# Reordering VectorE's splits and weight sums in a feed-forward turn of seven products

**Profiler page.** One profiled execution on the slowest core, in us unless ns is written; L12 is line 12 of the kernel. 1 busy time (PEld: TensorE's weight loads), 2 busy tenths in 40 slices (PEclk: granted clock), 3 DMA queues, 4 the chain that ended last, 5 costly groups with the idle time before them and its releaser, 6 DMA issues.

```text
span 1170.6 us, 17919 instructions
## 1 busy us (share of the span) xinstructions
PE 1162.6 (99%) x6742; PEld 1016.9 (87%) x6742; DVE 997.5 (85%) x1166; ACT 760.4 (65%) x972; POOL 148.5 (13%) x147
## 2 busy tenths in 40 slices
PE   9999999999999999999999999999999999999997
PEld 8888889889989888888888888889987898888886
DVE  6789997875657599999989999997786676999997
ACT  7676766753457567777566777654676556767763
POOL 1000121520142010110010101010012121111000
PEclk9999999999999999999999999999999999999999
DMA  9968985454445457999755999847623435689991
GB/s 318 335 196 228 276 250 181 146 182 141 143 144 181 144 180 208 264 265 279 227 192 175 260 274 257 260 143 212 215 93 125 143 111 164 217 246 271 271 262 59
DMA packets 171207, 241.05 MB, mean 206 GB/s; under 512 B 15632, under 2 KB 139920, under 8 KB 171024
## 3 DMA queue, kind: packets, MB, share of 16 engines
q1 hardware_dynamic: 163664, 213.30, 56.2%
q0 software_dynamic: 7344, 26.74, 11.8%
q10 hardware_dynamic: 144, 0.26, 0.1%
HBM read 213.02 MB, written 1.05 MB: 183 GB/s over the span
## 4 chain that ended last, share of the span: by engine, by line
PE 99%; DMA 0%; DVE 0%; POOL 0%; issue 0%; POOLq 0%; ACT 0%; DVEq 0%
PE ps L2320 31%; PE ps L2327 16%; PE ps L2299 15%; PE ps L2300 14%; PE ps L2301 14%; PE ps L2402 1%; PE ps L2589 1%; PE ps L3053 1%; PE ps L2909 1%; PE ps L3076 0%; PE ps L2597 0%; PE ps L3014 0%; DMA arena<-in_first 0%; PE ps L3011 0%; PE ps L2470 0%; PE ps L2661 0%
## 5 line engine op out<-in xcount | busy, mean ns | idle before, releaser
L2320 PE MATMUL ps<-hT,w_parts 128*128 128x512 f32 x1568 | 374.9, 391 | 0.7 <-DVE hT L1418 0.7
L2320 PEld LDWEIGHTS ps<-hT,w_parts 128*128 128x128 f32 x1568 | 290.0, 188 | 59.0 <-DVE w_parts L1445 0.8
L1376 DVE TENSOR_TENSOR w_parts<-raw,w_parts 128x2048 fp32r<-128x2048 f32 x82 | 189.1, 2315 | 55.0 <-ACT w_parts L758 54.9
L758 ACT ACTIVATE w_parts<-raw 128x2048 fp32r<-128x2048 f32 x85 | 162.4, 1921 | 73.4 <-PE ps L2301 70.4
L2327 PEld LDWEIGHTS ps<-hT,w_parts 128*128 128x128 f32 x1568 | 201.4, 191 | 8.0 <-DVE w_parts L1452 0.2
L2327 PE MATMUL ps<-hT,w_parts 128*128 128x256 f32 x1568 | 204.1, 283 | 0.0
L898 ACT ACTIVATE w_parts<-raw 128x2048 fp32r<-128x2048 f32 x78 | 148.8, 1908 | 0.5 <-DMA raw<-in_ffn_w_gate 0.5
L1600 DVE TENSOR_TENSOR w_parts<-raw,w_parts 128x2048 fp32r<-128x2048 f32 x60 | 137.1, 2285 | 0.4 <-ACT w_parts L898 0.4
L2254 POOL DMA_DIRECT2D xn<-arena x50 | 43.4, 868 | 494.1 <-ACT arena L909 494.1
L2299 PE MATMUL ps<-w_parts,hT 128*128 128x512 f32 (+1 forms) x240 | 91.0, 379 | 0.0
L2301 PE MATMUL ps<-w_parts,hT 128*128 128x512 f32 (+1 forms) x240 | 90.1, 375 | 0.0
(11 more groups left out here) (368 smaller groups left out, 2190.2 us busy)
## 6 DMA issues: line engine op xcount, KB each, us to landing
raw<-in_ffn_w_down SPq DMA_DIRECT2D x44, 1024.0 KB, 6.5
raw<-in_ffn_w_gate SPq DMA_DIRECT2D x43, 1024.0 KB, 5.5
raw<-in_ffn_w_up SPq DMA_DIRECT2D x43, 1024.0 KB, 7.8
xn<-arena POOLq DMA_DIRECT2D x50, 512.0 KB, 6.7
raw<-in_xattn_wkv SPq DMA_DIRECT2D x16, 1024.0 KB, 5.4
raw<-in_even_w_in SPq DMA_DIRECT2D x13, 1024.0 KB, 5.1
raw<-in_xattn_wq SPq DMA_DIRECT2D x8, 1024.0 KB, 5.4
raw<-in_xattn_wo SPq DMA_DIRECT2D x8, 1024.0 KB, 5.6
```

Source lines behind the costliest of these rows:

```text
L758: ins = nc.scalar.activation(hi, src, ACT.Copy)
L1376: ins = V.tensor_tensor(lo, src, hi.bitcast(F32), ALU.subtract)
L2320: mm(ps[:, bank0 + m, :], cols(w_hi, n, k, CW, m * P, (m + 1) * P), hT[:, k, :, :].rearrange("p a c -> p (a c)"), start=k == 0, stop=False)
```

**Timings so far.**

| what | before |
|---|---|
| time, median of 3 (lowest to highest) | 1173.37 us (1172.48 to 1173.82) |
| time of the profiled execution, and its span | 1172.38 us, 1170.6 us |
| TensorE busy | 1162.6 us (99%) |
| chain that ended last | TensorE 99% |
| TensorE idle ahead of its work, whole span | 0.9 us and 0.7 us, both in the first microseconds |
| VectorE busy; within 610 to 768 us, most of the third feed-forward network's turns | 997.5 us (85%); 154.32 of 158.00 us |
| ScalarE busy | 760.4 us (65%) |
| granted TensorE clock | 0.999 of full |

**Computes.**

```python
def swiglu(h, w_gate, w_up, w_down):
    return (jax.nn.silu(h @ w_gate) * (h @ w_up)) @ w_down

for layer in range(DEPTH):                       # DEPTH = 2
    h = rmsnorm(x, norm_w[layer, 0])
    x = x + 0.5 * swiglu(h, ffn_w_gate[layer, 0], ffn_w_up[layer, 0], ffn_w_down[layer, 0])
    ...                                          # mixer and cross attention
    h = rmsnorm(x, norm_w[layer, 3])
    x = x + 0.5 * swiglu(h, ffn_w_gate[layer, 1], ffn_w_up[layer, 1], ffn_w_down[layer, 1])
return rmsnorm(x, final_norm_w)
```

**Patch.** In `turn_mixed`, VectorE splits the up chunk of the next turn right behind the sums of the hidden blocks, ahead of the four weight sums. These now follow each other without other work between them, and the low part of the forms comes behind the fourth. The wait for the raw down weights thereby stands behind the split. No instruction is added or taken away, and no other engine's program is changed.

```diff
                     gu_sums(i)
+                    split(base + 3 + RING)
                     n, m = base + 4 + RING, (base + 4) % RING
                     dve.wait_ge(raw_in[m], (j - 1) * 16 + landed(n))
                     dve.wait_ge(lo_done, j * 3 + (base + 2))
                     w_sum(i, 0, Mixed.w_sums[:, 0, :], slot[:, 2, :], slot[:, 0, :], ALU.add)
                     dve.wait_ge(w_summed, i * 4 + (w_sums_at(f, 0) + 1))
                     w_sum(i, 1, slot[:, 0, :], slot[:, 1, :], slot[:, 0, :], ALU.subtract)
-                    split(base + 3 + RING)
                     w_sum(i, 2, Mixed.w_sums[:, 1, :], slot[:, 2, :], slot[:, 0, :], ALU.subtract)
+                    w_sum(i, 3, Mixed.w_sums[:, 2, :], slot[:, 3, :], Mixed.w_sums[:, 1, :], ALU.subtract)
                     forms_low(j)
-                    w_sum(i, 3, Mixed.w_sums[:, 2, :], slot[:, 3, :], Mixed.w_sums[:, 1, :], ALU.subtract)
                     dve.wait_ge(hi_done, (j - 1) * 3 + (n + 1))
```

**Outcome.** New time over old: 1.0047, so close to no change.

The changed kernel took 1178.40 us (median; 1176.56 to 1180.06), the one before 1172.92 us (1171.99 to 1174.19) in the same comparison: 1.0047 times as long, 95% interval 1.0037 to 1.0057. The profiled execution has a span of 1176.6 us (1170.6 before) at a granted clock of 0.998.

The account below looks back on a forecast made before the run. TensorE, busy for 99% of the span, was taken to set the time. VectorE's 1.0 us once plus nine turns of 0.05 us fit within 2.3 us of room, so 0 us change: 1173.4 us, range 1172.0 to 1175.2.

Parts of the forecast that it names:

- No instruction is added; two pauses are, of 0.11 us each: VectorE's four weight sums: following each other, they lengthen its turn by about 0.22 us to 15.95 us, 0.05 us over TensorE's.
- VectorE has 2.3 us of room, of which 1.0 us once and nine turns of 0.05 us take 1.5 us: VectorE's gate sum ends at 730.86, TensorE's seven products start behind 733.15; that room was to cover all added delay.
- The gate sum is the last thing that TensorE wants of VectorE: In a mixed turn, TensorE's seven products want VectorE's gate sum last, so 2.3 us of room there counts.
- The turn of the third network holds for all: VectorE's turn, read once as 15.73 us against TensorE's 15.90 us, was used for the whole kernel.
- The split asks for ScalarE's high part 1.0 us too early, once: VectorE's split wants it at 720.57, it ends at 721.59: 1.0 us of waiting once, staying as lag without repeating.
- Earlier release and later want of loads free nobody: Up slot released earlier, raw down weights wanted later: neither frees anything that holds TensorE up, so 0 us.
- The way to the slower side that the prediction named: VectorE turns of 16.05 us, only 1 us of room in some networks: TensorE waits 2 to 4 us; slower had 0.11.

**Why the prediction of no change was wrong.**

The main cause: the change takes two independent instructions (the split of the up chunk and the low part of the forms) from between VectorE's weight sums, each of which waits for the sum before it. Each of the two steps grows from 0.60 or 0.61 to 0.72 or 0.73 us, and VectorE's turn in the second and third network grows from 15.73 to 15.97 us. TensorE's turn is 15.89 us. So VectorE falls behind through a network where it used to pull ahead, and TensorE waits, mostly at the network's end. With the two sums made independent (by reading other blocks, so that the right sums are left out) and the order of the change kept, the kernel took 1173.76 us, 1.0007 (0.9993 to 1.0020) times the kernel before; with the change it took 1178.40 us, 1.0047 (1.0037 to 1.0057).

Below, VectorE's lead is the time from the end of its gate sum to the start of TensorE's seven products, which wait for that sum. The steps of the prediction, one by one:

- *No instruction is added; two pauses are, of 0.11 us each.* Right in kind and nearly in size: 0.24 us a turn instead of 0.22 us, a turn of 15.97 us where 15.95 us was worked out.
- *VectorE has 2.3 us of room, of which 1.0 us once and nine turns of 0.05 us take 1.5 us.* This is the step that failed: the room was read at one place and taken for all. It was read in the eighth of nine turns, where the lead had grown by 0.17 us in each turn before (and to 2.12 us, as the products start before the modelled end of the matmuls ahead of them). Every one of the last three networks starts with 0.95 to 0.96 us. A growing lead is not a reserve that the kernel starts with: the change stops its growth and takes 0.08 us in each of eight turns, which leaves 0.31 us in the second and third network. At the gate sum that is still no wait; it is too little at the next place.
- *The gate sum is the last thing that TensorE wants of VectorE.* This failed with it. It is true in the middle of a network, not in its last turn, where VectorE and not ScalarE reads the banks that TensorE needs next. In the second and third network a last lead of 1.28 us cost nothing, one of 1.07 us up to 0.08 us, one of 0.94 us 0.2 us and one of 0.31 us 0.84 us, as if TensorE wanted 1.15 us there (an estimate that fits these figures). So the kernel before, which starts with 0.96 us, lives on the growth as well. This place was not in the sum at all; it took 0.9, 0.8, 0.8 and 1.0 us in the four networks.
- *The turn of the third network holds for all*, which was taken for granted. In the fourth, VectorE's turn was already 15.82 us and became 16.08 us. Its lead was used up by the fifth turn (0.08 us), and from there TensorE ran at VectorE's 16.08 us: 1.9 us lost in that network, against 0.8 us in the third. The turn is longer there because the product behind the up sum starts 0.96 us after it, against 0.87 us in the third network; why it does is open.
- *The split asks for ScalarE's high part 1.0 us too early, once.* The wait exists, but not where it was put. It came once in the first network, 0.92 us, where the lead was 2.7 us. In the third network both pauses keep VectorE too late to meet it. Without the pauses it keeps the lead at about 1.07 us, which by itself costs 0.5 us in the whole kernel, by one profiled execution.
- *Earlier release and later want of loads free nobody.* TensorE gained nothing from them in any trace. In the first network a gate chunk that lands behind scattered loads cost 1.9 us in one execution of the changed kernel and 0.4 us in another. With those loads moved to the end of that network the wait for the chunk was gone, though a new wait for the loads themselves made that kernel slower as a whole (1186.29 us). Why the chunk came later after the change is not settled.

The way to the slower side that the prediction named had the mechanism nearly right, small leads eaten by longer turns, priced at about 1176.5 us and given 0.11. It put the turn at 16.05 us where the runs show 15.97 us, and 16.08 us in the fourth network. It counted thirty-three turns where VectorE's changed order runs in thirty, and it did not name the network's end, where most of the waiting came.

As a check of the cause from the other side, 0.24 us of useless VectorE work a turn in the old order also made a turn of 15.97 us and a kernel of 1176.73 us, 1.0022 (1.0009 to 1.0034) times the one before. It does not reach the changed kernel's loss, by 2 to 3 us. Two parts of that can be seen, each figure from one profiled execution. In the first network the useless work lost 0.06 us, the change 2.8 and 1.5 us. In the fourth, VectorE's turn with the useless work was 15.97 us and not 16.08 us where no load was late; at 15.97 us the changed kernel lost 0.8 us in the third network, at 16.08 us 1.9 us in the fourth.

**What to carry to other kernels.**

Where two engines run at almost the same period (15.73 and 15.89 us here), a quarter of a microsecond a turn decides which of them leads. Work out both periods, then follow the lead from the first turn to the last and through the hand-over to the next stage, and take the room where it is smallest. "TensorE never waits" says that there is some lead, not how much. Keep independent instructions between dependent ones on an engine that is nearly full; putting like with like undoes what the interleaving hid.

**What the runs showed of the hardware.**

A VectorE weight sum of 128 x 512 values that waits by semaphore for the sum right before it started 0.71 to 0.73 us after that one; an instruction behind a sum that has nothing left to wait for started 0.60 to 0.61 us after it. The fourth sum, made independent and without the wait, went from 0.73 to 0.60 us behind the third, so about 0.12 us go with the wait. The second sum reads no result of the first, and with its wait it stood 0.72 us behind it all the same. The 0.12 us are measured on these sums and do not hold for every wait: the product behind the up sum, which waits for that sum and for ScalarE, started 0.87 us after it in the third network and 0.96 us in the fourth, and what makes the difference is not shown. The Trainium skill, "VectorE: DVE Perf Modes", section "The DRAIN you can't avoid", says of chained copies that "the semaphore costs nothing extra here"; for a weight sum that waits for its forerunner this case's traces show 0.12 us, and the measurement decides.

Two small scattered loads, of 8 KB each, held up a chunk of 1 MB behind them: their issue took 6.7 us in the changed kernel, and the issue of the gate chunk behind them 3.4 us instead of the 0.4 us of most chunks:

```profile
124.61 6.70 SPq L713 DMA_DIRECT2D pe_pairs<-in_nsa_cmp_pe  x2
131.36 3.38 SPq L689 DMA_DIRECT2D raw<-in_ffn_w_gate  x1
```

With the two loads moved away the same chunk was issued earlier and in 0.37 us, and it landed 5.9 us after the start of its issue instead of 11.4 us:

```profile
129.06 0.37 SPq L689 DMA_DIRECT2D raw<-in_ffn_w_gate  x1
```
